# Half of a short convolution on GpSimd: the second chunk of each tile, seven instructions a tile

## What was changed

VectorE keeps chunk 0 of each tile, with the same four instructions. GpSimd takes chunk 1: a multiplication with the bias added for the first tap, then for each further tap a multiplication into one of two scratch rows (in an area that is filled only later) and an addition. Each of its instructions waits for the one before. Evacuations and SiLUs wait for both engines.

```diff
--- before.py
+++ after.py
@@ -262,6 +262,8 @@
         lc_ready = sem("lc_ready")
         decay_ready = sem("decay_ready")
         conv_done = sem("conv_done")
+        conv_pool_done = sem("conv_pool_done")
+        pool_step = sem("pool_step")
         xbc_ready = sem("xbc_ready")
         xs_turned = sem("xs_turned")
         xs_ready = sem("xs_ready")
@@ -363,11 +365,38 @@
                 elif stage == "mixer":
                     for m in range(TT):
                         reciprocal_roots(1)
-
-
-
                     pool.wait_ge(tab_ready, 1)
                     pool.dma_start(toep, tab[0:DA_HEADS, 1, :]).then_inc(tab_stored, 16)
+                    xp, cv = area(A_XP, 2, 2, S + 3), area(A_CV, 2, 2, S)
+                    t = area(A_XDT, 2, S)
+                    steps = 0
+
+                    def chain(instruction):
+                        nonlocal steps
+                        steps += 1
+                        instruction.then_inc(pool_step, 1)
+                        pool.wait_ge(pool_step, steps)
+
+                    for j in range(8):
+                        pool.wait_ge(evac_done, 4 + j + 1)
+                        if j >= 2:
+                            pool.wait_ge(xbc_ready, j - 1)
+                        o = cv[:, j % 2, 1, :]
+
+                        def tap(dst, k):
+                            w, u = column("conv_w", k * 16 + 2 * j + 1), xp[:, j % 2, 1, k:k + S]
+                            if k == 0:
+                                chain(pool.tensor_scalar(dst, u, w, column("conv_b", 2 * j + 1), ALU.mult, ALU.add))
+                            else:
+                                chain(pool.tensor_scalar(dst, u, w, None, ALU.mult))
+
+                        tap(o, 0)
+                        tap(t[:, 0, :], 1)
+                        chain(pool.tensor_tensor(o, o, t[:, 0, :], ALU.add))
+                        tap(t[:, 1, :], 2)
+                        chain(pool.tensor_tensor(o, o, t[:, 1, :], ALU.add))
+                        tap(t[:, 0, :], 3)
+                        pool.tensor_tensor(o, o, t[:, 0, :], ALU.add).then_inc(conv_pool_done, 1)
                     pool.wait_ge(tab_stored, 16)
                     pool.wait_ge(gated, 1)
                     pool.dma_start(area(A_BIAS, DA_HEADS, S),
@@ -1036,10 +1065,12 @@
                     if j < 8:
                         if j >= 2:
                             act.wait_ge(conv_done, j - 1)
+                            act.wait_ge(conv_pool_done, j - 1)
                         evacuate(xp[:, j % 2, :, 3:S + 3], shape=True)
                     if j >= 1:
                         i = j - 1
                         act.wait_ge(conv_done, i + 1)
+                        act.wait_ge(conv_pool_done, i + 1)
                         if i < 4:
                             dst = xsT[:, i % 2, :]
                             if i >= 2:
@@ -1401,14 +1432,14 @@
                     dve.wait_ge(evac_done, at.proj + 4 + j + 1)
                     if j >= 2:
                         dve.wait_ge(xbc_ready, j - 1)
+                    o = cv[:, j % 2, 0, :]
                     for tap in range(CONV_W):
-                        for c in range(2):
-                            w = column("conv_w", tap * 16 + 2 * j + c)
-                            o, i = cv[:, j % 2, c, :], xp[:, j % 2, c, tap:tap + S]
-                            if tap == 0:
-                                last = dve.tensor_scalar(o, i, w, column("conv_b", 2 * j + c), ALU.mult, ALU.add)
-                            else:
-                                last = dve.scalar_tensor_tensor(o, i, w, o, ALU.mult, ALU.add)
+                        w = column("conv_w", tap * 16 + 2 * j)
+                        u = xp[:, j % 2, 0, tap:tap + S]
+                        if tap == 0:
+                            last = dve.tensor_scalar(o, u, w, column("conv_b", 2 * j), ALU.mult, ALU.add)
+                        else:
+                            last = dve.scalar_tensor_tensor(o, u, w, o, ALU.mult, ALU.add)
                         if tap < CONV_W - 1:
                             chain(last)
                     last.then_inc(conv_done, 1)
```

## The program it belongs to

```python
CONV_WIDTH = 4
def causal_dwconv(u, w, b):
    y = lax.conv_general_dilated(u, w[:, None, :], window_strides=(1,),
                                 padding=[(CONV_WIDTH - 1, 0)],
                                 dimension_numbers=('NWC', 'WIO', 'NWC'),
                                 feature_group_count=u.shape[-1])
    return y + b

def hybrid_mixer(...):
    z, xbc, dt_raw, q, k, v = split_sizes(h @ w_in, IN_SIZES)
    xbc = jax.nn.silu(causal_dwconv(xbc, conv_w, conv_b))
    xs, bs, cs = jnp.split(xbc, [SSD_WIDTH, SSD_WIDTH + SSD_GROUPS * SSD_STATE], axis=-1)
    ...
```

## Where the time went without the edit

| | before |
|---|---|
| median of three runs | 2199.24 us (2198.86 to 2199.46) |
| profiled execution | 2194.5 us |
| span of its trace | 2192.7 us |
| TensorE matmul busy | 1992.9 us (91%) |
| VectorE busy | 1077.6 us (49%) |
| ScalarE busy | 910.4 us (42%) |
| GpSimd busy | 54.2 us (2%), 92 instructions |
| chain that ended last | TensorE 87%, VectorE 6%, ScalarE 3%, GpSimd 1% |

### One profiled run, no edit

One profiled execution on the slowest core, in us unless ns is written; L12 is line 12 of the kernel. 1 busy time (PEld: TensorE's weight loads), 2 busy tenths in 40 slices (PEclk: granted clock), 3 DMA queues, 4 the chain that ended last, 5 costly groups with the idle time before them and its releaser, 6 DMA issues.

```text
span 2192.7 us, 32606 instructions
## 1 busy us (share of the span) xinstructions
PE 1992.9 (91%) x13586; PEld 1840.8 (84%) x13586; DVE 1077.6 (49%) x1136; ACT 910.4 (42%) x1157; POOL 54.2 (2%) x92
## 2 busy tenths in 40 slices
PE   7999969859989998999779899999997987989998
PEld 7998958738978997999678799989987966978997
DVE  4445575464435445544544444454453274435444
ACT  5344433443444443444344444344443364444433
POOL 0000000000000001000000000000000000000000
PEclk9999988959999999999989999999997698989999
DMA  6454423403424555455334355545543312424543
GB/s 247 176 190 155 152 96 115 154 1 134 173 80 162 190 180 190 169 188 187 134 109 146 105 183 185 181 158 190 190 155 116 115 39 77 173 77 163 184 179 134
DMA packets 46193, 325.50 MB, mean 148 GB/s; under 512 B 5165, under 2 KB 5301, under 8 KB 7712
## 3 DMA queue, kind: packets, MB, share of 16 engines
q1 hardware_dynamic: 44064, 316.51, 40.2%
q0 software_dynamic: 2048, 7.82, 1.1%
HBM read 323.25 MB, written 1.06 MB: 148 GB/s over the span
## 4 chain that ended last, share of the span: by engine, by line
PE 87%; DVE 6%; ACT 3%; issue 1%; POOL 1%; DMA 1%; SPq 0%; POOLq 0%; DVEq 0%; ACTq 0%
PE PS L405 26%; PE PS L406 26%; PE PS L407 26%; PE PS L469 1%; PE PS L544 1%; ACT w_hi L881 1%; PE PS L520 1%; DVE w_lo L1267 1%; DVE x L1316 1%; PE PS L803 1%; ACT arena L912 1%; POOL sums L336 1%; PE PS L659 1%; PE PS L839 1%; DVE mT_lo L1303 1%
## 5 line engine op out<-in xcount | busy, mean ns | idle before, releaser
L1267 DVE TENSOR_TENSOR w_lo<-raw,w_hi 128x2048 fp32r<-128x2048 f32 x299 | 685.4, 2293 | 849.8 <-ACT w_hi L881 849.5
L881 ACT ACTIVATE w_hi<-raw 128x2048 fp32r<-128x2048 f32 x299 | 571.8, 1913 | 519.5 <-PE PS L407 519.4
L405 PE MATMUL PS<-xT_hi,w_hi 128*128 128x256 f32 x2688 | 770.6, 287 | 2.5 <-DVE xT_lo L1303 2.5
L406 PE MATMUL PS<-xT_lo,w_hi 128*128 128x256 f32 x2688 | 766.7, 285 | 0.0
L407 PE MATMUL PS<-xT_hi,w_lo 128*128 128x256 f32 x2688 | 766.3, 285 | 0.0
L405 PEld LDWEIGHTS PS<-xT_hi,w_hi 128*128 128x128 f32 x2688 | 522.8, 195 | 9.1 <-issue 5.6
L406 PEld LDWEIGHTS PS<-xT_lo,w_hi 128*128 128x128 f32 x2688 | 522.6, 194 | 2.3
L407 PEld LDWEIGHTS PS<-xT_hi,w_lo 128*128 128x128 f32 x2688 | 522.1, 194 | 0.0
L405 PE MATMUL PS<-w_hi,mT_hi 128*128 128x512 f32 (+1 forms) x880 | 327.1, 372 | 14.1 <-DVE mT_lo L1303 10.8
L406 PE MATMUL PS<-w_lo,mT_hi 128*128 128x512 f32 (+1 forms) x880 | 326.0, 370 | 0.0
L407 PE MATMUL PS<-w_hi,mT_lo 128*128 128x512 f32 (+1 forms) x880 | 325.1, 369 | 0.0
(11 more groups left out here) (219 smaller groups left out, 1633.7 us busy)
## 6 DMA issues: line engine op xcount, KB each, us to landing
raw<-weights SPq DMA_DIRECT2D x299, 1024.0 KB, 4.8
arena<-mems POOLq DMA_DIRECT2D x3, 1024.0 KB, 5.3
arena<-rowsD POOLq DMA_DIRECT2D x4, 512.0 KB, 5.4
x<-x_in SPq DMA_DIRECT2D x2, 512.0 KB, 3.8
arena<-toep POOLq DMA_DIRECT2D x1, 1024.0 KB, 6.0
arena<-band POOLq DMA_DIRECT2D x1, 1024.0 KB, 5.2
out<-x SPq DMA_DIRECT2D x2, 512.0 KB, 3.1
con<-consts SPq DMA_DIRECT2D x1, 466.0 KB, 7.3
```

Of the source, the lines that this page charges most:

```text
L405: pe.matmul(out, lh, rh, start=start, stop=False, skip_group_check=True)
L406: pe.matmul(out, lh, rl, start=False, stop=False, skip_group_check=True)
L881: act.activation(w_hi[:, slot, :], raw[:, raw_slot, :], ACT.Copy).then_inc(hi_ready, 1)
L1267: dve.tensor_tensor(w_lo[:, slot, :], raw[:, raw_slot, :], w_hi[:, slot, :], ALU.subtract).then_inc(lo_ready, 1)
```

## Expected

The prediction expected GpSimd's share of the convolution to bound the eight tiles, at 9.0 us each against 6.26 us before: 8 x (9.0 - 6.26) = 22 us more, giving 2221 us, range 2204 to 2243 us.

## On the chip

Run time went up by 0.67%.

| | before | after |
|---|---|---|
| median | 2199.15 us (2198.86 to 2199.46, 4 runs) | 2213.51 us (2213.19 to 2214.29, 4 runs) |
| profiled execution | 2194.5 us | 2213.42 us |
| span of its trace | 2192.7 us | 2211.6 us |
| VectorE busy | 1077.6 us | 1072.5 us |
| GpSimd busy | 54.2 us, 92 instructions | 116.0 us, 148 instructions |

The kernel became 14.4 us slower: ratio 1.0067, 95% interval 1.0055 to 1.0079.

The account below looks back on a forecast made before the run.

Parts of the forecast that it names:

- The budget of 6.26 us a tile: In the mixer's eight-tile convolution loop, 50.1 us before the change gave 6.26 us a tile, which GpSimd must not exceed.
- The price of the seven instructions: GpSimd's seven dependent instructions in each convolution tile: 0.6 to 0.9 us each, 4.2 to 6.3 us, plus some 0.6 us waits.
- The slope between a GpSimd addition to one element and one to 16: GpSimd additions took 0.23 us for one element and 0.27 us for 16; extended to 256 elements, this gave 0.9 us.
- GpSimd held while VectorE reads two operands from SBUF: A one-element GpSimd addition lasted 1.29 us, to just behind VectorE's weight split; one split of 2.29 us falls in each tile.
- The size of the hold: GpSimd held 2.3 to 4 us in each convolution tile, making a tile 7.1 to 10.9 us, likeliest 9.0 us.
- The fused taps: VectorE's fused multiply-add instructions in each convolution tile may hold GpSimd too, for up to 1.7 us more.
- Nothing given back behind the loop: The 22 us added in the eight convolution tiles stay in the total; nothing later in the kernel recovers any of it.
- VectorE's relief of up to 1.9 us a tile: One multiplication and three fused instructions leave VectorE in each convolution tile, at most 0.41 + 3 x 0.48 = 1.9 us.

## Review

### Why the prediction held, and which term was too large

The forecast was a slowdown to 2221 us, in a range of 2204 to 2243 us; the kernel took 2213.51 us, against 2199.15 us before. The main cause: **while VectorE subtracts for a weight split (2.29 us, one a tile), the GpSimd instruction that begins meanwhile is held until the split is over, which makes its seven instructions 8.3 us a tile instead of 6.2 us, where a tile had 6.26 us.** With the split cut to 16 of 2048 columns in these eight tiles alone, the kernel took 2197.84 us (ratio 0.9997, 0.9987 to 1.0007). The loop over the eight tiles, from its first evacuation to its last SiLU, took 51.0 us, against 66.9 us with the whole split and 50.7 us before the change.

- *The budget of 6.26 us a tile, from the 50.1 us between the first evacuation's end and the last SiLU before the change.* Right. With the split cut, GpSimd took 6.2 to 6.3 us a tile, the loop 51.0 us, and nothing was lost.
- *The price of the seven instructions, 4.2 to 6.3 us and some 0.6 us for the waits.* Right: 5.64 us in seven and 0.55 us between them in the one tile that met no split. The slope between a GpSimd addition to one element and one to 16, 0.9 us for 256 elements, met the plain multiplications (0.92 us). The additions took 0.72 us and the multiplication with the bias 0.55 us where VectorE was out of its way.
- *GpSimd held while VectorE reads two operands from SBUF.* Right as a mechanism: the 2.77 us addition ended 0.61 us behind the split, where a free one takes 0.72 us. The Trainium skill, page "SBUF — State Buffer", section "Who interferes with whom", says that a VectorE instruction with two SBUF inputs contends with a GpSimd instruction that reads SBUF; the trace agrees, with 2.77 us against 0.72 us. Cutting the split showed that it holds GpSimd; that its two inputs are the reason was not tested apart.
- *The size of the hold, 2.3 to 4 us a tile, and with it 9.0 us a tile.* This is the step that missed. The instructions that met a split took 15.8 us over their free prices in eight tiles, 2.0 us each, and a tile took (318.05 - 251.92) / 8 = 8.27 us. The fused taps, which the forecast let hold GpSimd for up to 1.7 us more, added some 0.3 us: an addition that met them took 0.84 us for 0.72 us, the first multiplication 0.72 us for 0.55 us. There it was mostly VectorE that gave way, with a median of 0.66 us for a tap that took 0.48 us before, at no cost, since VectorE idled over 3 us before most of the splits. With 8.27 us in the forecast's own sum, 8 x (8.27 - 6.26) = 16.1 us; the loop lost 16.2 us.
- *Nothing given back behind the loop.* Right, by the traces. Against a second trace of the kernel before, the changed kernel began the loop 2.7 us earlier, lost 16.2 us in it and took 1.1 us more behind it: 14.6 us by the spans, where the medians differ by 14.4 us. The start of the loop varies by itself: two executions of the kernel before differ there by 3.6 us, most of which fits the granted TensorE clock ahead of it (0.83 and 0.75 from 230 to 250 us, means over its two levels of 1.2 and 2.4 GHz).
- *VectorE's relief of up to 1.9 us a tile, of which only the last tile's part could show.* Right: with GpSimd cut to one instruction a tile, the loop was 1.5 us shorter than before, 49.2 us, and not eight times that, as TensorE's projections set the pace in all tiles but the last.

That GpSimd's sum sets the time, and not merely some wait on it, was shown by another run: with a bias added in GpSimd's three plain multiplications, which made each 0.34 us shorter, the kernel took 2205.6 us, 7.7 us less of a loss, where 8 x 3 x 0.34 = 8.2 us would be the whole of it.

### What to carry to other kernels

Before work moves to an idle engine, ask what it shares with the engine that it relieves. Here half of the work of 3.4 us a tile became 6.2 us on GpSimd, which still fitted once the split was cut, and 8.3 us in the company of VectorE's whole split, which did not. The collision was built in and came in all but the last tile: once GpSimd was behind, its last addition released a SiLU, behind which ScalarE evacuated and rounded, and the rounding released the split, 3.5 us on, in the middle of GpSimd's next tile. And relief is worth only what the engine holds up: VectorE ended last in one tile of eight, so 1.5 us was all there was to win.

### What was not expected of the hardware

- On GpSimd a multiplication by a per-partition scalar took 0.92 us for 128 x 256 fp32, and the same with a second, per-partition scalar added 0.56 to 0.60 us: more arithmetic in a third less time. An addition of two tensors took 0.72 us, so the plain multiplication with one tensor input was the dearest of the three. The Trainium skill, page "GPSIMD Engine Reference", section "4.1 Engine selection", calls one-input work on GpSimd roughly line-rate and two-input work about twice as slow as on VectorE. In this trace the plain multiplication, with one tensor input, took longer than the addition with two (0.92 us against 0.72 us), and over twice the 0.41 us of VectorE's multiplication with the bias; for this form the measurement decides.
- The hold works both ways. In the first tile of the kernel after, the split came while GpSimd was in an addition, and took 2.86 us in place of 2.29 us:

```profile
253.60 0.74 POOL L395 TENSOR_TENSOR arena<-arena 128x256 f32<-128x256 f32 x1
253.63 2.86 DVE L1298 TENSOR_TENSOR w_lo<-raw,w_hi 128x2048 fp32r<-128x2048 f32 x1 [8.17 <-ACT w_hi L910]
254.44 2.85 POOL L391 TENSOR_SCALAR arena<-arena,col 128x256 f32<-128x256 f32 x1
```

The addition that was already running finished in its usual time and the split waited; then the multiplication of line 391, begun during the split, was held in its turn. With the split cut to 16 columns the same showed: the first one, begun 0.04 us after a GpSimd addition, took 0.73 us, the others 0.17 to 0.20 us.
